# One decoder layer on one core: every chunk of the first matrix as three fp32r products, state-space scans merged, masked spreading on ScalarE

## The chip, the cores and the metric

The kernel runs on one core of a Trainium2 chip. The metric is the device time of one execution in microseconds (us), the median of the runs.

## The reference

264 tokens (256 of a prompt, 8 single-token samples) pass through one hybrid layer. All is fp32.

```python
z = x @ w_in                      # 264 x 2048 by 2048 x 9216
u_a, q_b, f_b, i_b, g_b, gate_a, gate_b = jnp.split(z, SPLIT_POINTS, axis=-1)
# branch A: diagonal complex state space, 64 groups x 64 states, x_t = a x_(t-1) + b u_t along positions
y_a, s5_re_new, s5_im_new = s5_mixer(u_a, ...)          # ends with GELU and a sigmoid GLU
# branch B: gated matrix recurrence, 8 heads, S_t = diag(f_t) S_(t-1) + k_t v_t^T, o_t = S_t^T q_t
y_b, hg_new = hgrn2_mixer(q_b, f_b, i_b, g_b, ...)
merged = sigmoid(gate_a) * (y_a @ w_ba) + sigmoid(gate_b) * (y_b @ w_bb)
h = layer_norm(alpha * x + merged @ w_o)
x_new = layer_norm(alpha * h + hierarchical_moe(h) + sigmoid(h @ w_pg) * (p @ w_pp))
```

## The kernel before

The weights come as chunks of 512 x 512 (1 MB), four in a ring; `w_in` is chunks 0 to 71, followed by the GLU, branch and output matrices up to chunk 107, and then the experts. In chunks 0 to 43 and from 72 on, ScalarE rounds a chunk to fp32r (`hi`), VectorE subtracts it to get the rest (`lo`), and TensorE adds three fp32r products per 128 x 128 tile (48 matmuls per chunk). Chunks 44 to 71 are multiplied as they landed, in whole fp32; the profile records each such product as two matmuls (32 per chunk). The state-space branch runs inside chunks 13 to 50, in 32 steps (two steps per pair of states), each put at a position counted in chunks; the recurrence follows in chunks 51 to 71, in two halves of four heads, each with a third of block levels, then outer products and samples. Each engine runs its program in order: on ScalarE and VectorE the rounding of chunk c+1 stands ahead of chunk c's other work. Two `hi` buffers are freed when TensorE has finished a chunk.

Of the kernel before, what the change touches and what calls it, by code (L numbers as in the profile page):

```python
# [86 lines left out]
SPLIT_IN = 11  # L87


def is_split(n):  # L90
    return n < 4 * SPLIT_IN or n >= N_GLU


def split_count(n):

    return n if n <= 4 * SPLIT_IN else (4 * SPLIT_IN if n <= N_GLU else n - N_GLU + 4 * SPLIT_IN)


def build(nc, t, outs):
# [65 lines left out]
    GA = at("GA", R_GAB, [P, KD, NT])  # L165
    GB = at("GB", R_GAB + KD * NT * 4, [P, KD, NT])
    XH = at("XH", R_GAB, [P, KD, NT], F32R)
    XL = at("XL", R_GAB + KD * NT * 4, [P, KD, NT], F32R)
# [10 lines left out]
    wA = at("wA", R_AR + 49152, [P, 2, 2, T])  # L179
    wB = at("wB", R_AR + 53248, [P, 2, 2, T])  # L180
    assert router_at + 8192 <= sigtmp_at + 2 * NT * 4
    xpair = [at("xpair0", router_at, [P, 2, 2, T]), at("xpair1", router_at + 4096, [P, 2, 2, T])]
# [49 lines left out]
    MH = at("MH", R_Z + ZSZ, [P, KD, NT], F32R)  # L232
# [95 lines left out]
    with ExitStack() as ctx:  # L328
# [25 lines left out]
        xh_done, xt_done = sem("x_high_done"), sem("x_split_done")  # L354
# [10 lines left out]
        fin_read = sem("s5_last_columns_read")  # L365
        yt_ready, gelu_done = sem("y_ready"), sem("gelu_done")
# [59 lines left out]
        def s5_time(tau):  # L426

            return 13 + 1.3 * tau if tau < 24 else 43.75 + 0.75 * (tau - 23)
# [5 lines left out]
        for i in range(NST // 2):  # L434
            fin_at.setdefault(min(int(s5_time(2 * i + 1) + 1.5), S5_END), []).append(i)
        s5_pe = {}
# [129 lines left out]
        def _(pe):  # L566
# [38 lines left out]
            def dense_chunk(n, blk, nk, kq, last_kq, xh, xl, xraw, slot, hslot, ahead=None):  # L605

                for m in range(4):
                    if ahead is not None:
                        ahead(m)
                    if kq == 0 and blk >= 1:  # L610
                        pe.wait_ge(acc_read[m], blk)
                    for k in range(nk):
                        cols = slice(k * 512 + m * 128, k * 512 + (m + 1) * 128)
                        first, stop = kq == 0 and k == 0, last_kq and k == nk - 1
                        kx = kq * nk + k
                        if xh is None:
                            ins = mm(bank[m][:, 0:NT], raw[:, slot, cols], xraw[:, kx], first, stop)
                        else:
                            ins = mm3(bank[m][:, 0:NT], hi[:, hslot, cols], lo[:, slot, cols],
                                      xh[:, kx], xl[:, kx], first, stop)  # L620
                    if last_kq and m < 3:
                        ins.then_inc(acc_ready, 1)
# [144 lines left out]
            for c in range(N_GLU):  # L767
# [66 lines left out]
                if c < 4:  # L834
                    pe.wait_ge(xt_done, 4 * c + 4)
                if is_split(c):
                    pe.wait_ge(lo_done, split_count(c) + 1)
                    dense_chunk(c, c // 4, 4, c % 4, c % 4 == 3, XH, XL, None, c % RD, split_count(c) % RH,
                                steps_of_quarter)
                else:  # L840
                    pe.wait_ge(landed[c % RD], 16 * (c // RD + 1))
                    dense_chunk(c, c // 4, 4, c % 4, c % 4 == 3, None, None, XT, c % RD, 0, steps_of_quarter)

            def dense(n0, n1, blk0, kqs, xh, xl, after=None, parts=(0, 0)):
                for n in range(n0, n1):
# [3 lines left out]
                    pe.wait_ge(lo_done, split_count(n) + 1)  # L849
                    dense_chunk(n, blk, 4, kq, kq == kqs - 1, xh, xl, None, n % RD, split_count(n) % RH)  # L850
# [393 lines left out]
        def _(sp):  # L1244
# [39 lines left out]
            def slot_free(c):  # L1284
# [9 lines left out]
                elif c < 4:  # L1294
                    sp.wait_ge(a_lo, 9)
# [89 lines left out]
        def _(pool):  # L1385
# [3 lines left out]

            for k in range(KD):  # L1390
                side_read(pool, ("x", k))
                nc.gpsimd.tensor_tensor(XL[:, k, :], XT[:, k, :], XH[:, k, :].bitcast(F32),
                                        ALU.subtract).then_inc(xt_done, 1)
# [84 lines left out]
        def _(act):  # L1478
# [16 lines left out]
            def high(n):  # L1495

                s = split_count(n)
                act.wait_ge(landed[n % RD], 16 * (n // RD + 1))
                if s >= RH:
                    prev = n - RH if n - RH >= N_GLU or n < N_GLU else 4 * SPLIT_IN - RH + (n - N_GLU)  # L1500
                    act.wait_ge(chunk_used, prev + 1)
                nc.scalar.activation(hi[:, s % RH, :], raw[:, n % RD, :], ACT.Copy).then_inc(hi_done, 1)  # L1502

            def hgrn(hg, p):
# [11 lines left out]
                if p == 8:  # L1516
                    for c in range(2):
                        b, read = side(("k", hg, c))
                        nc.scalar.activation(ktok[:, c].rearrange("p h v -> p (h v)"), b[:, :],
                                             ACT.Copy).then_inc(read, 1)  # L1520
                if p == 9:
                    b, read = side(("S", hg, 0))
                    nc.scalar.activation(S0[:, :, :].rearrange("p h v -> p (h v)"), b[:, :],
                                         ACT.Copy).then_inc(read, 1)
                if what == "sample":
# [13 lines left out]

            def bulk(xh, xraw, ready):  # L1540
# [4 lines left out]
            for c in range(N_GLU):  # L1545
                blk = c // 4
                if c + 1 < 4 * SPLIT_IN:
                    high(c + 1)
# [17 lines left out]
                if c == 7:  # L1566
                    b, read = side("s")
                    nc.scalar.activation(sT[:, :, :].rearrange("p r n -> p (r n)"), b[:, :], ACT.Copy).then_inc(
                        read, 1)
                for i in fin_at.get(c, []):  # L1570
# [13 lines left out]
                if c == N_GLU - 1:  # L1584
                    high(N_GLU)
                if c % 4 == 3:
                    for m in range(4):
# [6 lines left out]
                        if z == 5 and j == 0:  # L1594
                            act.wait_ge(chunk_used, 4 * SPLIT_IN)
                        dst = (U, Q, FG, IV, G)[z][:, j] if z < 5 else (
                            GA[:, J - 5 * KW] if J < 5 * KW + KD else GB[:, J - 5 * KW - KD])
# [5 lines left out]
            for n in range(N_GLU, N_END):  # L1603
# [5 lines left out]
                if N_BA < n <= N_O and n % 2 == 0:  # L1609
                    js = slice(4 * ((n - N_BA) // 2 - 1), 4 * ((n - N_BA) // 2))  # L1610
                    bulk(MH[:, js, :], GA[:, js, :], (a_raw, 2 + (n - N_BA) // 2))
# [188 lines left out]
        def _(dve):  # L1800
# [18 lines left out]
            def low(n):  # L1819

                s = split_count(n)
                dve.wait_ge(hi_done, s + 1)
                v.tensor_tensor(lo[:, n % RD, :], raw[:, n % RD, :], hi[:, s % RH, :].bitcast(F32),  # L1823
                                ALU.subtract).then_inc(lo_done, 1)

            v.memset(ones[:, :], 1.0).then_inc(s_ones, 1)

            for k in range(KD):
                b, read = side(("x", k))
                dve.wait_ge(xh_done, k + 1)  # L1830
                v.tensor_copy(XT[:, k, :], b[:, 0:NT]).then_inc(read, 1)
# [142 lines left out]
            def s5(tau):  # L1974
# [5 lines left out]
                def four(z):  # L1980
                    return z.rearrange("p r (h t) -> p (r h) t", h=2)

# [3 lines left out]
                def scans(h):  # L1986
                    hs = slice(h * HALF, (h + 1) * HALF)
                    for q in range(2):
                        m = mag[:, 2 * i + q:2 * i + q + 1].to_broadcast([P, HALF])
                        for ri in range(2):  # L1990
                            init = 0.0 if h == 0 else x[:, q, ri, HALF - 1:HALF]
                            link(v.tensor_tensor_scan(wA[:, q, ri, hs], m, wA[:, q, ri, hs], init,  # L1992
                                                      ALU.mult, ALU.add))
                    settle()

                def turn_back(h):
                    hs = slice(h * HALF, (h + 1) * HALF)
                    link(v.tensor_tensor(x[:, :, :, hs], wA[:, :, :, hs], tab(Pr), ALU.mult))  # L1998
                    link(v.tensor_tensor(wB[:, :, :, hs], wA[:, :, :, hs], tab(Pi), ALU.mult))  # L1999
                    settle()  # L2000
                    link(v.tensor_tensor(x[:, :, 0, hs], x[:, :, 0, hs], wB[:, :, 1, hs], ALU.subtract))  # L2001
                    return v.tensor_tensor(x[:, :, 1, hs], x[:, :, 1, hs], wB[:, :, 0, hs], ALU.add)
# [842 lines left out]
```

## Time and profile before

| what | us |
|---|---|
| median of 3 runs (lowest, highest) | 1416.13 (1415.57, 1417.81) |
| span of the profiled execution | 1412.7 |
| first and last start of chunk 0 to 43's first product | 23.2, 330.1 |
| first and last start of the whole-fp32 products | 332.4, 606.1 |
| VectorE busy in 385-420, 420-455, 455-490 | 28.68, 19.03, 13.13 |
| VectorE busy in 490-525, 525-560, 560-595 | 30.50, 19.03, 13.14 |
| mean of one `hi` on ScalarE, one 256-element combine of a step, one masked spreading on VectorE | 1.914, 0.419 to 0.426, 1.220 |

TensorE is busy for 93% of the span, VectorE for 54%, ScalarE for 27%. The stretch that the change touches ends near 607 us; the span's last part is the experts, where the chain of work that ended last has transfers of expert weights in it. In 385 to 595 us the VectorE figures come twice, once per half of the recurrence (105 us each); 44 chunks take 23.2 to 330 us, 6.97 us each.

### The profile page before, as it was taken

The numbers are of one execution on the slowest core, as the hardware profiler recorded it, in microseconds if no ns is written. First come the engines' busy times: TensorE is split into PE (matmuls) and PEld (weight loads), VectorE is DVE, ScalarE is ACT, GpSimd is POOL, SyncE is SP. The second block draws the span as 40 slices with busy tenths as digits, with TensorE's granted clock in tenths as the row PEclk, the third lists the DMA queues.
The fourth block names the chain that finished last, engine by engine and source line by source line (L and its number), as shares of the span: only waits on it lengthen the run. The fifth ranks groups of instructions, "written<-read, shape, count | busy, mean of one in ns | idle before, by whom it ended". The sixth has DMA issues, their size and how long they took to land.

```text
span 1412.7 us, 21557 instructions
## 1 busy us (share of the span) xinstructions
PE 1310.7 (93%) x8981; PEld 1022.8 (72%) x8981; DVE 756.8 (54%) x1254; ACT 376.9 (27%) x553; POOL 100.4 (7%) x116
## 2 busy tenths in 40 slices
PE   7999999999999999999999999999988999997674
PEld 5999999998788888799999985664634654653231
DVE  3889989898785385365674465112042123130227
ACT  3433333331110210353343354410012023022121
POOL 3750000000010100100100001000000000020000
PEclk9999999999999999999999999999999999998987
DMA  9444444444343633645654588999999899999993
GB/s 247 157 150 149 150 149 150 150 149 142 125 146 101 212 129 103 216 149 188 190 176 152 186 325 316 402 369 405 407 409 407 336 338 398 403 404 409 409 406 141
DMA packets 141342, 351.36 MB, mean 249 GB/s; under 512 B 21104, under 2 KB 22752, under 8 KB 141240
## 3 DMA queue, kind: packets, MB, share of 16 engines
q1 hardware_dynamic: 137432, 339.43, 66.1%
q0 software_dynamic: 3808, 10.50, 2.3%
q8 instruction: 73, 1.20, 0.3%
q14 instruction: 29, 0.24, 0.1%
HBM read 342.65 MB, written 7.18 MB: 248 GB/s over the span
## 4 chain that ended last, share of the span: by engine, by line
PE 71%; DVE 13%; DMA 9%; issue 3%; ACT 2%; SPq 1%; POOL 0%; DVEq 0%; ACTq 0%
PE bank L583 68%; DMA mslot<-in_w_exp_up 5%; DMA mslot<-in_w_exp_down 3%; DVE lo L1823 2%; DVE wA L1992 2%; ACT hi L1502 1%; PE bank L598 1%; DVE xpair L1998 1%; DVE wB L1999 1%; SPq L1332 1%; DVE atok L2653 1%; DVE xpair L2001 1%; DVE wA L2011 1%; DVE wB L2011 1%; DMA out<-Sf 0%
## 5 line engine op out<-in xcount | busy, mean ns | idle before, releaser
L1823 DVE TENSOR_TENSOR lo<-raw,hi 128x2048 fp32r<-128x2048 f32 x79 | 185.9, 2354 | 109.9 <-ACT hi L1502 109.5
L1502 ACT ACTIVATE hi<-raw 128x2048 fp32r<-128x2048 f32 x79 | 151.2, 1914 | 251.4 <-PE bank L583 251.4
L583 PE MATMUL bank<-XH,hi 128*128 128x264 f32 x704 | 205.5, 292 | 10.2 <-DVE lo L1823 6.0
L583 PE MATMUL bank<-XT,raw 128*128 128x264 f32 x896 | 212.5, 391 | 0.8 <-ACT GA L1599 0.8
L583 PE MATMUL bank<-XL,hi 128*128 128x264 f32 x704 | 201.3, 286 | 0.0
L583 PE MATMUL bank<-XH,lo 128*128 128x264 f32 x704 | 200.2, 284 | 0.0
L583 PEld LDWEIGHTS bank<-XT,raw 128*128 128x128 f32 x896 | 167.4, 191 | 32.0 <-issue 4.1
L583 PE MATMUL bank<-mslot,Xg 128*32 128x512 f32 (+1 forms) x1024 | 140.5, 636 | 30.5 <-DMA mslot<-in_w_exp_up 30.5
L583 PEld LDWEIGHTS bank<-XH,hi 128*128 128x128 f32 x704 | 133.6, 190 | 17.1 <-issue 8.7
L583 PEld LDWEIGHTS bank<-XL,hi 128*128 128x128 f32 x704 | 133.7, 190 | 0.0
L583 PEld LDWEIGHTS bank<-XH,lo 128*128 128x128 f32 x704 | 133.4, 189 | 0.0
L583 PEld LDWEIGHTS bank<-mslot,Xg 128*32 128x32 f32 (+1 forms) x1024 | 38.3, 119 | 108.4 <-issue 107.4
L583 PE MATMUL bank<-HT,mslot 128*128 128x264 f32 x512 | 116.6, 387 | 0.0
L583 PEld LDWEIGHTS bank<-HT,mslot 128*128 128x128 f32 x512 | 96.5, 190 | 19.0 <-issue 2.5
L2684 DVE SCALAR_TENSOR_TENSOR hid<-bank,combg,gsil 128x256 f32<-128x256 f32 x9 | 4.4, 484 | 179.7 <-ACT gsil L1730 179.5
L2653 DVE TENSOR_TENSOR atok<-atok,bank 128x512 f32<-128x512 f32 (+1 forms) x105 | 64.6, 673 | 60.2 <-PE bank L583 60.2
L583 PE MATMUL bank<-mslot,hidT 128*32 128x512 f32 (+1 forms) x448 | 66.2, 680 | 19.6 <-DMA mslot<-in_w_exp_down 19.6
L583 PE MATMUL bank<-MH,hi 128*128 128x264 f32 x256 | 73.1, 286 | 0.0
L583 PE MATMUL bank<-ML,hi 128*128 128x264 f32 x256 | 72.8, 284 | 0.0
L583 PE MATMUL bank<-MH,lo 128*128 128x264 f32 x256 | 72.4, 283 | 0.0
L583 PEld LDWEIGHTS bank<-mslot,hidT 128*32 128x32 f32 (+1 forms) x448 | 18.6, 127 | 61.3 <-issue 60.8
L1702 ACT ACTIVATE Xg<-bank,ln 128x256 f32<-128x256 f32 (+1 forms) x80 | 39.0, 540 | 72.8 <-PE bank L583 72.7
(440 smaller groups left out, 2116.9 us busy)
## 6 DMA issues: line engine op xcount, KB each, us to landing
raw<-in_w_in SPq DMA_DIRECT2D x72, 1024.0 KB, 5.1
mslot<-in_w_exp_gate SPq DMA_DIRECT2D x128, 512.0 KB, 10.3
mslot<-in_w_exp_up SPq DMA_DIRECT2D x128, 512.0 KB, 12.0
mslot<-in_w_exp_down SPq DMA_DIRECT2D x60, 1024.0 KB, 14.0
raw<-in_w_out SPq DMA_DIRECT2D x16, 1024.0 KB, 5.0
mslot<-in_w_ple_gate SPq DMA_DIRECT2D x16, 1024.0 KB, 14.3
raw<-in_w_branch_b SPq DMA_DIRECT2D x8, 1024.0 KB, 5.0
raw<-in_w_branch_a SPq DMA_DIRECT2D x8, 1024.0 KB, 5.1
```

The costliest lines, as they stand in the source:

```text
L583: return nc.tensor.matmul(out, w, x, start=start, stop=stop)
L598: last = nc.tensor.transpose(b[:, t0:t0 + tn], xtok[0:tn, tt, k * 128:(k + 1) * 128], ident[0:tn, 0:tn])
L1332: sp.dma_start(dst.rearrange("p (k f) -> p k f", k=4), src[:, 4 * s:4 * s + 4, :]).then_inc(m_land[lane(c)], 16)
L1502: nc.scalar.activation(hi[:, s % RH, :], raw[:, n % RD, :], ACT.Copy).then_inc(hi_done, 1)
L1702: last = nc.scalar.activation(Xg[:, k, 0:n], b[:, cs], ACT.Identity, bias=ln1[:, 1, k:k + 1], scale=ln1[:, 0, k:k + 1])
L1823: v.tensor_tensor(lo[:, n % RD, :], raw[:, n % RD, :], hi[:, s % RH, :].bitcast(F32), ALU.subtract).then_inc(lo_done, 1)
L1992: link(v.tensor_tensor_scan(wA[:, q, ri, hs], m, wA[:, q, ri, hs], init, ALU.mult, ALU.add))
L1998: link(v.tensor_tensor(x[:, :, :, hs], wA[:, :, :, hs], tab(Pr), ALU.mult))
L1999: link(v.tensor_tensor(wB[:, :, :, hs], wA[:, :, :, hs], tab(Pi), ALU.mult))
L2001: link(v.tensor_tensor(x[:, :, 0, hs], x[:, :, 0, hs], wB[:, :, 1, hs], ALU.subtract))
L2011: last = v.tensor_tensor(four(z[:, q]), bu, tb[:, 2 * i + q, :].unsqueeze(1).to_broadcast([P, 4, HALF]), ALU.mult)
L2653: v.tensor_tensor(atok[0:tn, tt, cs], atok[0:tn, tt, cs], b[0:tn, :], ALU.add).then_inc(read, 1)
```

## The change

All 72 chunks of `w_in` now go through `hi`, `lo` and three products; the whole-fp32 path is gone. So `x` is kept as its two halves, the low one written by VectorE from PSUM (before: a copy on VectorE and a subtraction on GpSimd), and put together again in four additions later, while the branch products run. Buffers move: half of the gates lies where recurrence inputs were, behind waits. The state-space scans of a pair of states, four of 128 elements for each half of the positions, become one of 512, with decay rows made by ScalarE whose zeros restart the scan, and the carry added to the first elements ahead of the second one. Steps stand 1.15 chunks apart throughout (before 1.3, then 0.75), and the recurrence starts at chunk 50. The masked spreading of the samples' values moves from one operation on VectorE to eight on ScalarE.

```diff
@@ -84,16 +84,6 @@
 N_IN, N_GLU, N_BB, N_BA, N_O, N_END = 0, 72, 76, 84, 92, 108
-SPLIT_IN = 11
-
-
-def is_split(n):
-    return n < 4 * SPLIT_IN or n >= N_GLU
-
-
-def split_count(n):
-
-    return n if n <= 4 * SPLIT_IN else (4 * SPLIT_IN if n <= N_GLU else n - N_GLU + 4 * SPLIT_IN)
...
@@ -162,10 +152,20 @@
     FG = at("FG", R_Z + 2 * ZSZ, [P, KW, NT])
     IV = at("IV", R_Z + 3 * ZSZ, [P, KW, NT])
     G = at("G", R_Z + 4 * ZSZ, [P, KW, NT])
-    GA = at("GA", R_GAB, [P, KD, NT])
-    GB = at("GB", R_GAB + KD * NT * 4, [P, KD, NT])
-    XH = at("XH", R_GAB, [P, KD, NT], F32R)
-    XL = at("XL", R_GAB + KD * NT * 4, [P, KD, NT], F32R)
+    GA = at("GA", R_GAB + KD * NT * 4, [P, KD, NT])
+    GBL = at("GBL", router_at, [P, 4, NT])
+    assert router_at + 4 * NT * 4 <= sigtmp_at
+
+    def GB(J):
+
+        return (IV, FG, Q, GBL)[J // 4][:, J % 4, :]
+
+    def GB4(blk):
+
+        return (IV, FG, Q, GBL)[blk][:, 0:4, :]
+
+    XH = at("XH", R_XT, [P, KD, NT], F32R)
+    XL = at("XL", R_GAB, [P, KD, NT], F32R)
     raw = at("raw", R_RAW, [P, RD, 2048])
     lo = at("lo", R_RAW, [P, RD, 2048], F32R)
     hi = at("hi", R_HI, [P, RH, 2048], F32R)
...
@@ -176,9 +176,11 @@
     CT = at("CT", R_AR + 40960, [P, 2, KW, 128])
-    wA = at("wA", R_AR + 49152, [P, 2, 2, T])
-    wB = at("wB", R_AR + 53248, [P, 2, 2, T])
+    wA = at("wA", R_AR + 49152, [P, 2, 2, 2, HALF])
+    wB = at("wB", R_AR + 53248, [P, 2, 2, 2, HALF])
     assert router_at + 8192 <= sigtmp_at + 2 * NT * 4
+    magz = at("magz", R_AR + 57344, [P, 2, 2, HALF])
+    onesz = at("onesz", R_AR + 59392, [P, HALF])
     xpair = [at("xpair0", router_at, [P, 2, 2, T]), at("xpair1", router_at + 4096, [P, 2, 2, T])]
...
@@ -229,7 +231,7 @@
     YBL = at("YBL", R_AR + 5 * ZSZ, [P, KW, NT], F32R)
-    MH = at("MH", R_Z + ZSZ, [P, KD, NT], F32R)
+    MH = at("MH", R_Z, [P, KD, NT], F32R)
...
@@ -425,7 +428,7 @@
 
-            return 13 + 1.3 * tau if tau < 24 else 43.75 + 0.75 * (tau - 23)
+            return 13 + 1.15 * tau
...
@@ -433,6 +436,9 @@
             fin_at.setdefault(min(int(s5_time(2 * i + 1) + 1.5), S5_END), []).append(i)
+        decay_at = {12: [0]}
+        for i in range(1, NST // 2):
+            decay_at.setdefault(int(s5_time(2 * i - 1) + 1e-6) + 1, []).append(i)
...
@@ -613,11 +619,8 @@
                         kx = kq * nk + k
-                        if xh is None:
-                            ins = mm(bank[m][:, 0:NT], raw[:, slot, cols], xraw[:, kx], first, stop)
-                        else:
-                            ins = mm3(bank[m][:, 0:NT], hi[:, hslot, cols], lo[:, slot, cols],
-                                      xh[:, kx], xl[:, kx], first, stop)
+                        ins = mm3(bank[m][:, 0:NT], hi[:, hslot, cols], lo[:, slot, cols],
+                                  xh[:, kx], xl[:, kx], first, stop)
...
@@ -832,22 +835,18 @@
                             hgrn(hg, p)
 
                 if c < 4:
-                    pe.wait_ge(xt_done, 4 * c + 4)
-                if is_split(c):
-                    pe.wait_ge(lo_done, split_count(c) + 1)
-                    dense_chunk(c, c // 4, 4, c % 4, c % 4 == 3, XH, XL, None, c % RD, split_count(c) % RH,
-                                steps_of_quarter)
-                else:
-                    pe.wait_ge(landed[c % RD], 16 * (c // RD + 1))
-                    dense_chunk(c, c // 4, 4, c % 4, c % 4 == 3, None, None, XT, c % RD, 0, steps_of_quarter)
+                    for k in range(4 * c, 4 * c + 4):
+                        stored(("x", k))
+                pe.wait_ge(lo_done, c + 1)
+                dense_chunk(c, c // 4, 4, c % 4, c % 4 == 3, XH, XL, c % RD, c % RH, steps_of_quarter)
 
             def dense(n0, n1, blk0, kqs, xh, xl, after=None, parts=(0, 0)):
                 for n in range(n0, n1):
                     kq, blk = (n - n0) % kqs, blk0 + (n - n0) // kqs
                     if n - n0 < parts[1]:
                         pe.wait_ge(a_lo, parts[0] + kq)
-                    pe.wait_ge(lo_done, split_count(n) + 1)
-                    dense_chunk(n, blk, 4, kq, kq == kqs - 1, xh, xl, None, n % RD, split_count(n) % RH)
+                    pe.wait_ge(lo_done, n + 1)
+                    dense_chunk(n, blk, 4, kq, kq == kqs - 1, xh, xl, n % RD, n % RH)
                     if after is not None and kq == 1 and blk > blk0:
                         after(blk - blk0 - 1)
                 if after is not None:
...
@@ -1292,6 +1291,7 @@
                 elif c < 4:
+                    sp.wait_ge(x_whole, 4)
                     sp.wait_ge(a_lo, 9)
...
@@ -1386,11 +1386,6 @@
                 return x[0, :, h].rearrange("b k v -> k b v")
-
-            for k in range(KD):
-                side_read(pool, ("x", k))
-                nc.gpsimd.tensor_tensor(XL[:, k, :], XT[:, k, :], XH[:, k, :].bitcast(F32),
-                                        ALU.subtract).then_inc(xt_done, 1)
...
@@ -1494,12 +1489,10 @@
             def high(n):
 
-                s = split_count(n)
                 act.wait_ge(landed[n % RD], 16 * (n // RD + 1))
-                if s >= RH:
-                    prev = n - RH if n - RH >= N_GLU or n < N_GLU else 4 * SPLIT_IN - RH + (n - N_GLU)
-                    act.wait_ge(chunk_used, prev + 1)
-                nc.scalar.activation(hi[:, s % RH, :], raw[:, n % RD, :], ACT.Copy).then_inc(hi_done, 1)
+                if n >= RH:
+                    act.wait_ge(chunk_used, n - RH + 1)
+                nc.scalar.activation(hi[:, n % RH, :], raw[:, n % RD, :], ACT.Copy).then_inc(hi_done, 1)
...
@@ -1518,10 +1511,13 @@
                                              ACT.Copy).then_inc(read, 1)
+                    spread(hg, 0)
                 if p == 9:
                     b, read = side(("S", hg, 0))
                     nc.scalar.activation(S0[:, :, :].rearrange("p h v -> p (h v)"), b[:, :],
                                          ACT.Copy).then_inc(read, 1)
+                if what == "outer" and hh + 1 < HG:
+                    spread(hg, hh + 1)
                 if what == "sample":
...
@@ -1537,6 +1533,17 @@
+            def spread(hg, hh):
+
+                if hh == 0:
+                    side_read(act, ("sv", hg))
+                else:
+                    act.wait_ge(misc_ready, misc["ou", hg, hh - 1, 1][0] + 1)
+                for s in range(NB):
+                    last = nc.scalar.activation(svblk[:, s, :], svq[:, hh * 128:(hh + 1) * 128].bitcast(F32),
+                                                ACT.Copy, scale=maskQ[:, s:s + 1])
+                last.then_inc(h_blk, 1)
+
             def bulk(xh, xraw, ready):
...
@@ -1544,8 +1551,7 @@
                 blk = c // 4
-                if c + 1 < 4 * SPLIT_IN:
-                    high(c + 1)
+                high(c + 1)
                 if c == 1:
                     act.wait_ge(ang_ready, 1)
...
@@ -1567,6 +1573,15 @@
                         read, 1)
+                for i in decay_at.get(c, []):
+                    if i == 0:
+                        act.wait_ge(s_ones, 2)
+                        side_read(act, "bus")
+                    else:
+                        act.wait_ge(xt_ready, 2 * i)
+                    for q in range(2):
+                        nc.scalar.activation(magz[:, q], onesz[:, :].unsqueeze(1).to_broadcast([P, 2, HALF]), ACT.Copy,
+                                             scale=mag[:, 2 * i + q:2 * i + q + 1]).then_inc(mag_ready, 1)
                 for i in fin_at.get(c, []):
...
@@ -1591,10 +1604,16 @@
                             act.wait_ge(blk_ready, 2)
-                        if z == 5 and j == 0:
-                            act.wait_ge(chunk_used, 4 * SPLIT_IN)
+                        if J == 5 * KW + KD:
+                            act.wait_ge(misc_ready, misc["sv", 0][0] + 1)
+                        if J == 5 * KW + KD + 4:
+                            act.wait_ge(h_new, HG)
+                        if J == 5 * KW + KD + 8:
+                            act.wait_ge(misc_ready, misc["os", 0, HG - 1][0] + 1)
+                        if J == 5 * KW + KD + 12:
+                            act.wait_ge(h_scread, 32)
                         dst = (U, Q, FG, IV, G)[z][:, j] if z < 5 else (
-                            GA[:, J - 5 * KW] if J < 5 * KW + KD else GB[:, J - 5 * KW - KD])
+                            GA[:, J - 5 * KW] if J < 5 * KW + KD else GB(J - 5 * KW - KD))
                         func = {0: ACT.Copy, 1: ACT.Silu, 3: ACT.Copy, 4: ACT.Silu}
                         nc.scalar.activation(dst, src, func[z] if z in func else ACT.Sigmoid).then_inc(
...
@@ -1608,6 +1627,8 @@
                     js = slice(4 * ((n - N_BA) // 2 - 1), 4 * ((n - N_BA) // 2))
+                    if n == N_BA + 2:
+                        act.wait_ge(a_lo, 5)
                     bulk(MH[:, js, :], GA[:, js, :], (a_raw, 2 + (n - N_BA) // 2))
...
@@ -1818,17 +1839,19 @@
 
-                s = split_count(n)
-                dve.wait_ge(hi_done, s + 1)
-                v.tensor_tensor(lo[:, n % RD, :], raw[:, n % RD, :], hi[:, s % RH, :].bitcast(F32),
+                dve.wait_ge(hi_done, n + 1)
+                v.tensor_tensor(lo[:, n % RD, :], raw[:, n % RD, :], hi[:, n % RH, :].bitcast(F32),
                                 ALU.subtract).then_inc(lo_done, 1)
 
             v.memset(ones[:, :], 1.0).then_inc(s_ones, 1)
+            link(v.memset(onesz[:, :], 1.0))
+            settle()
+            v.memset(onesz[:, 0:1], 0.0).then_inc(s_ones, 1)
 
             for k in range(KD):
                 b, read = side(("x", k))
                 dve.wait_ge(xh_done, k + 1)
-                v.tensor_copy(XT[:, k, :], b[:, 0:NT]).then_inc(read, 1)
+                v.tensor_tensor(XL[:, k, :], b[:, 0:NT], XH[:, k, :].bitcast(F32), ALU.subtract).then_inc(read, 1)
...
@@ -1977,46 +2000,48 @@
                 pair = slice(2 * i, 2 * i + 2)
                 x = xpair[i % 2]
 
-                def four(z):
-                    return z.rearrange("p r (h t) -> p (r h) t", h=2)
-
                 def tab(tb):
                     return tb[:, pair, :].unsqueeze(2).to_broadcast([P, 2, 2, HALF])
 
                 def scans(h):
-                    hs = slice(h * HALF, (h + 1) * HALF)
-                    for q in range(2):
-                        m = mag[:, 2 * i + q:2 * i + q + 1].to_broadcast([P, HALF])
-                        for ri in range(2):
-                            init = 0.0 if h == 0 else x[:, q, ri, HALF - 1:HALF]
-                            link(v.tensor_tensor_scan(wA[:, q, ri, hs], m, wA[:, q, ri, hs], init,
-                                                      ALU.mult, ALU.add))
+                    if h == 0:
+                        dve.wait_ge(mag_ready, 2 * i + 2)
+                    else:
+                        for q in range(2):
+                            first = wA[:, 1, q, :, 0:1]
+                            link(v.scalar_tensor_tensor(out=first, in0=x[:, q, :, HALF - 1:HALF],
+                                                        scalar=mag[:, 2 * i + q:2 * i + q + 1], in1=first,
+                                                        op0=ALU.mult, op1=ALU.add))
+                        settle()
+                    w = wA[:, h].rearrange("p q r t -> p (q r t)")
+                    link(v.tensor_tensor_scan(w, magz[:, :, :, :].rearrange("p q r t -> p (q r t)"), w, 0.0,
+                                              ALU.mult, ALU.add))
                     settle()
 
                 def turn_back(h):
                     hs = slice(h * HALF, (h + 1) * HALF)
-                    link(v.tensor_tensor(x[:, :, :, hs], wA[:, :, :, hs], tab(Pr), ALU.mult))
-                    link(v.tensor_tensor(wB[:, :, :, hs], wA[:, :, :, hs], tab(Pi), ALU.mult))
+                    link(v.tensor_tensor(x[:, :, :, hs], wA[:, h], tab(Pr), ALU.mult))
+                    link(v.tensor_tensor(wB[:, h], wA[:, h], tab(Pi), ALU.mult))
                     settle()
-                    link(v.tensor_tensor(x[:, :, 0, hs], x[:, :, 0, hs], wB[:, :, 1, hs], ALU.subtract))
-                    return v.tensor_tensor(x[:, :, 1, hs], x[:, :, 1, hs], wB[:, :, 0, hs], ALU.add)
+                    link(v.tensor_tensor(x[:, :, 0, hs], x[:, :, 0, hs], wB[:, h, :, 1], ALU.subtract))
+                    return v.tensor_tensor(x[:, :, 1, hs], x[:, :, 1, hs], wB[:, h, :, 0], ALU.add)
 
                 if not second:
                     for q in range(2):
                         dve.wait_ge(bu_ready, 2 * i + q + 1)
-                        bu = bank[4 + q][:, :].rearrange("p (r t) -> p r t", r=4)
+                        bu = bank[4 + q][:, :].rearrange("p (r h t) -> p h r t", r=2, h=2)
                         if i and q == 0:
                             dve.wait_ge(xt_ready, 2 * i)
                         for z, tb in ((wA, Pr), (wB, Pi)):
-                            last = v.tensor_tensor(four(z[:, q]), bu,
-                                                   tb[:, 2 * i + q, :].unsqueeze(1).to_broadcast([P, 4, HALF]),
-                                                   ALU.mult)
+                            last = v.tensor_tensor(z[:, :, q], bu,
+                                                   tb[:, 2 * i + q, :].unsqueeze(1).unsqueeze(1).to_broadcast(
+                                                       [P, 2, 2, HALF]), ALU.mult)
                             if z is wA:
                                 link(last)
                         last.then_inc(bu_read, 1)
                     dve.wait_ge(bu_read, 2 * i + 2)
-                    link(v.tensor_tensor(wA[:, :, 0], wA[:, :, 0], wB[:, :, 1], ALU.add))
-                    link(v.tensor_tensor(wA[:, :, 1], wA[:, :, 1], wB[:, :, 0], ALU.subtract))
+                    link(v.tensor_tensor(wA[:, :, :, 0], wA[:, :, :, 0], wB[:, :, :, 1], ALU.add))
+                    link(v.tensor_tensor(wA[:, :, :, 1], wA[:, :, :, 1], wB[:, :, :, 0], ALU.subtract))
                     settle()
                     scans(0)
                     return
...
@@ -2103,17 +2128,6 @@
                         bank[4 + n % 2][:, :].rearrange("p (q t) -> p q t", q=4)).then_inc(h_scread, 1)
-
-            def spread(hg, hh):
-
-                if hh == 0:
-                    side_read(dve, ("sv", hg))
-                else:
-                    dve.wait_ge(misc_ready, misc["ou", hg, hh - 1, 1][0] + 1)
-                v.tensor_tensor(svblk[:, :, :],
-                                svq[:, hh * 128:(hh + 1) * 128].bitcast(F32).unsqueeze(1).to_broadcast([P, NB, 128]),
-                                maskQ.unsqueeze(2).to_broadcast([P, NB, 128]),
-                                ALU.mult).then_inc(h_blk, 1)
...
@@ -2163,8 +2177,6 @@
                     scores(hg, p)
-                if p == 8:
-                    spread(hg, 0)
                 if p == 9:
...
@@ -2195,8 +2207,6 @@
                     v.memset(told, 0.0).then_inc(h_new, 1)
-                    if hh + 1 < HG:
-                        spread(hg, hh + 1)
                 if p == "mean":
...
@@ -2219,8 +2229,7 @@
             for c in range(N_GLU):
-                if c + 1 < 4 * SPLIT_IN:
-                    low(c + 1)
+                low(c + 1)
                 if c == 0:
...
@@ -2496,11 +2503,17 @@
                     v.memset(told, 0.0).then_inc(a_raw, 1)
+                if N_BB <= n < N_BB + 4:
+                    js = slice(4 * (n - N_BB), 4 * (n - N_BB) + 4)
+                    if n == N_BB:
+                        dve.wait_ge(chunk_used, N_GLU)
+                    v.tensor_tensor(XT[:, js, :], XH[:, js, :].bitcast(F32), XL[:, js, :].bitcast(F32),
+                                    ALU.add).then_inc(x_whole, 1)
                 if N_BB <= n < N_BA and n % 2 == 1:
                     for m in range(4):
                         J = 4 * ((n - N_BB) // 2) + m
                         summed(dve, BLK_BB + J // 4, m)
-                        v.tensor_tensor(GB[:, J, :], bank[m][:, 0:NT], GB[:, J, :], ALU.mult).then_inc(
+                        v.tensor_tensor(GB(J), bank[m][:, 0:NT], GB(J), ALU.mult).then_inc(
                             acc_read[m], 1)
...
@@ -2512,7 +2525,7 @@
                         dve.wait_ge(acc_read[m], BLK_BA + blk + 1)
-                    v.tensor_tensor(GA[:, js, :], GA[:, js, :], GB[:, js, :], ALU.add).then_inc(a_raw, 1)
+                    v.tensor_tensor(GA[:, js, :], GA[:, js, :], GB4(blk), ALU.add).then_inc(a_raw, 1)
                 if N_O + 4 < n < N_END and (n - N_O) % 4 == 1:
...
@@ -2520,6 +2533,8 @@
                         summed(dve, BLK_O + J // 4, m)
+                        if J == 0:
+                            dve.wait_ge(x_whole, 4)
                         v.scalar_tensor_tensor(out=XT[:, J, :], in0=XT[:, J, :], scalar=ALPHA,
                                                in1=bank[m][:, 0:NT], op0=ALU.mult, op1=ALU.add).then_inc(
```

## Rows read from the trace of the kernel before

**Rows 1.** Timeline, TensorE: start, length, operation; whole-fp32 chunks in the recurrence.

```profile
426.73 5.51 PE L583 MATMUL bank<-XT,raw 128*128 128x264 f32 x24
432.07 1.95 PE L583 MATMUL bank<-qt,kt 128*128 128x128 f32 x16
```

**Rows 2.** Windows: stretch, busy us by engine; last: TensorE clock, DMA share, GB/s.

```profile
280.00:315.00 35.00, 34.36 (x282) 32.55 (x282) 32.18 (x51) 11.34 (x11) 0.00 (x0) 1.00 0.47 154
...
490.00:525.00 35.00, 33.72 (x201) 29.07 (x195) 30.50 (x55) 6.31 (x11) 1.64 (x2) 1.00 0.44 149
...
630.00:665.00 35.00, 35.00 (x290) 35.00 (x290) 19.54 (x21) 13.14 (x9) 1.25 (x2) 1.00 0.56 190
```

**Rows 3.** Groups by line of VectorE in the state-space stage, 140 to 315 us.

```profile
L1823 DVE TENSOR_TENSOR lo<-raw,hi 128x2048 fp32r<-128x2048 f32 x26 | 59.5, 2289 | 13.0 <-ACT hi L1502 12.8
L1992 DVE TENSOR_TENSOR_SCAN wA<-mag,xpair,wA 128x128 f32<-128x128 f32 x40 | 16.1, 465 | 0.4
L1998 DVE TENSOR_TENSOR xpair<-wA,Pr 128x512 f32<-128x512 f32 x20 | 13.8, 688 | 0.3
```

More of the change, by code:

```diff
@@ L352, in build @@
         chain = sem("vector_chain")
-        xh_done, xt_done = sem("x_high_done"), sem("x_split_done")
+        xh_done, x_whole = sem("x_high_done"), sem("x_whole_again")
         a_hi, a_lo, a_raw = sem("act_high"), sem("act_low"), sem("act_raw")
@@ L365, in build @@
         fin_read = sem("s5_last_columns_read")
+        mag_ready = sem("s5_decay_rows_ready")
         yt_ready, gelu_done = sem("y_ready"), sem("gelu_done")
@@ L603, in _, with dense_chunk @@
                 pe.wait_ge(misc_read[b], uses[b])
-            def dense_chunk(n, blk, nk, kq, last_kq, xh, xl, xraw, slot, hslot, ahead=None):
+            def dense_chunk(n, blk, nk, kq, last_kq, xh, xl, slot, hslot, ahead=None):
                 for m in range(4):
@@ L1583, in _ @@
                             bulk(YGH[:, 4 * i:4 * i + 4, :], U[:, 4 * i:4 * i + 4, :], (gelu_done, 1))
-                if c == N_GLU - 1:
-                    high(N_GLU)
                 if c % 4 == 3:
@@ L2271, in _ @@
                                             ALU.subtract).then_inc(a_lo, 1)
-                if c == N_GLU - 1:
-                    low(N_GLU)
             dve.wait_ge(a_hi, 3)
```

## The prediction

> TensorE sets the pace of the first matrix. Before, the whole-word products of chunks 44 to 71 put 24 matmuls into 5.34 us [rows 1], 0.22 us each and 7.1 us for a chunk's 32. Three-product chunks alone put 290 into 35 us [rows 2], 0.121 us each and 5.8 us for 48. So 28 chunks lose 1.3 us of TensorE each, 37 us in all.
>
> Not all of it can come through, because each of these chunks now also needs 1.9 us of ScalarE for the high half and 2.3 us of VectorE for the low half [rows 3], and both run in order. In the state-space stage it is busy 32.2 of 35 us already, with TensorE at 34.4 [rows 2], and its only real idle is for ScalarE's high halves, which wait for TensorE. The steps come closer, 1.15 for 1.3 chunks. By the 256- and 512-element operations (0.42 and 0.69 us, so about 0.15 us fixed), four scans of up to 0.47 us [rows 3] become one of an estimated 1.3 us, 0.3 us less per step after the small carries. I put a chunk there at 7.15 us, TensorE-bound with small waits: some 264 us for chunks 13 to 49, where chunks 13 to 50 took 280 (31 of 6.97 us, then 332 to 396 us); the fiftieth goes to the recurrence.
>
> The recurrence has two halves of 105 us. Its opening third holds 30.5 us of VectorE work in 35 [rows 2]; with four low halves that is about 40 us, so there VectorE takes over and the gain is lost. The later two thirds, which lose the spreading to ScalarE, should fall to 32 us each. A half stays at 104 us with half a chunk more in it. The start gains about 1 us, since VectorE makes the low half of x itself. Sum: 16 + 2 + 1, about 19 us off, near 1397 us.
>
> The strongest way to the other side: ScalarE's and VectorE's in-order waits chain high half, low half and recurrence step, the last 28 chunks run at 10.5 us instead of 9.8, and the time is about 1435 us.
>
> I predict 1397 us, range 1382 to 1410; faster 0.86, same 0.04, slower 0.10.

## The result and the profile after

The changed kernel takes 1446.45 us (median; 1445.15 to 1453.76) against 1416.97 us before (four runs of each): slower by 2.1%, ratio 1.0209 with a 95% interval of 1.0178 to 1.0241. The span of the profiled execution went from 1412.7 to 1443.9 us.

The page after (span; engines; TensorE's granted clock in 40 slices; the groups that answer to the split chunks):

```profile
span 1443.9 us, 22587 instructions
PE 1295.7 (90%) x9429; PEld 1034.1 (72%) x9429; DVE 807.4 (56%) x1216; ACT 459.4 (32%) x677; POOL 87.9 (6%) x100
PEclk9999999999899989999999999999999999998887
L1843 DVE TENSOR_TENSOR lo<-raw,hi 128x2048 fp32r<-128x2048 f32 x107 | 248.7, 2325 | 165.6 <-ACT hi L1495 165.1
L1495 ACT ACTIVATE hi<-raw 128x2048 fp32r<-128x2048 f32 x107 | 204.9, 1915 | 345.3 <-PE bank L589 345.3
```

TensorE is busy for 15 us less than before, and yet the span is 31 us longer: the time went into waits. `lo` waits for `hi` for 165 us (109.5 us before, when fewer chunks were split), and `hi` for TensorE for 345 us (251.4 us before), that is for one of its two buffers.

Windows after (columns as in [rows 2]): the same stage of the state-space steps, a stretch of the recurrence, and a stretch of pure three-product chunks:

```profile
280.00:315.00 35.00, 33.16 (x278) 30.89 (x279) 31.36 (x41) 15.33 (x20) 0.00 (x0) 1.00 0.40 133
490.00:525.00 35.00, 25.80 (x193) 23.09 (x194) 17.49 (x29) 11.29 (x19) 4.31 (x5) 0.80 0.50 167
...
700.00:735.00 35.00, 35.00 (x291) 35.00 (x290) 21.80 (x21) 12.59 (x9) 6.55 (x10) 1.00 0.62 189
```

Pure chunks run as before (291 matmuls in 35 us). In the recurrence TensorE stands idle for 9 of 35 us from 490 us on, while VectorE is busy for half of the stretch only, and the granted clock falls to 0.80.

The whole-fp32 products of [rows 1] are gone. VectorE's groups by line from 140 to 315 us answer to [rows 3]:

```profile
L1843 DVE TENSOR_TENSOR lo<-raw,hi 128x2048 fp32r<-128x2048 f32 x24 | 54.9, 2289 | 8.4 <-ACT hi L1495 8.1
L2017 DVE TENSOR_TENSOR_SCAN wA<-magz,wA 128x512 f32<-128x512 f32 x21 | 25.7, 1224 | 0.7
L2023 DVE TENSOR_TENSOR xpair<-wA,Pr 128x512 f32<-128x512 f32 x21 | 14.4, 688 | 0.3
```

One operation costs what it did, and one merged scan takes 1.22 us.

By the starts of each chunk's first matmul, the span splits so (us; each row is a difference of two starts in the trace):

| stage | before | after |
|---|---|---|
| up to chunk 0 | 23.2 | 23.6 |
| chunks 0 to 12 | 91.1 | 91.5 |
| chunks 13 to 47 | 253.1 | 257.9 |
| chunks 48 and 49 | 19.6 | 35.4 |
| chunks 50 to 71 | 220.4 | 229.1 |
| the rest | 805.3 | 806.4 |

Nearly all of the loss, 29 of 31 us, lies in chunks 13 to 71, and half of it in the two chunks where the state-space stage ends and the recurrence is about to begin. Split at chunk 44 instead, where the kernel before went over to whole fp32: chunks 13 to 43, three products in both kernels, take 227.9 us for 218.2, and chunks 44 to 71 take 294.5 us for 275.0.

TensorE's waits from 370 to 640 us after (engine, line, whom it waited for: us in total, times, longest):

```profile
PE bank L686 <- DVE kk L2158: 11.9, 2, 6.4
PE bank L589 <- DVE Sc L2127: 9.6, 6, 2.9
PE bank L589 <- DVE rr L2216: 8.5, 2, 4.8
PE bank L589 <- DVE xpair L2027: 5.9, 1, 5.9
PE bank L589 <- DVE flagf L2209: 5.0, 2, 2.5
```

The same view of the kernel before, 370 to 610 us, begins with:

```profile
PE bank L583 <- DVE rr L2206: 1.6, 1, 1.6
PE bank L683 <- DVE kk L2144: 1.3, 1, 1.3
```

TensorE does not wait for `lo` in these rows: it waits for steps of the recurrence, and once for the last pair of states (`xpair`). Why those are late shows in VectorE's timeline (start, length, operation, in brackets the idle time before it and who ended it), at the recurrence's beginning, ahead of chunk 50:

```profile
390.17 0.06 DVE L2272 MEMSET flagf<- 128x1 f32 x1
398.27 2.29 DVE L1843 TENSOR_TENSOR lo<-raw,hi 128x2048 fp32r<-128x2048 f32 x1 [8.04 <-ACT hi L1495]
400.48 0.19 DVE L1864 RECIPROCAL oml<-lbraw 128x8 f32<-128x8 f32 x1
...
401.31 1.40 DVE L2155 TENSOR_SCALAR FG<-FG,oml,lb 128x264 f32<-128x264 f32 x4
402.75 0.71 DVE L2158 TENSOR_SCALAR kk<-FG 128x1056 f32<-128x1056 f32 x1
```

in ScalarE's, for the high half that this low half needs:

```profile
396.33 1.91 ACT L1495 ACTIVATE hi<-raw 128x2048 fp32r<-128x2048 f32 x1 [11.23 <-PE bank L589]
```

and in the chain of work that ended last, over the same time (start, us, what):

```profile
389.37 6.87 PE bank L589 x48
...
396.33 1.92 ACT hi L1495
...
401.31 1.41 DVE FG L2155 x4
402.75 0.72 DVE kk L2158
...
403.51 1.87 PE bank L686 x8
```

VectorE stands idle for 8.04 us in front of the low half of chunk 51, with the whole first step of the recurrence behind it, which needs nothing of that chunk. The low half waits for the high half, the high half for the buffer that chunk 49 holds, so it starts when TensorE has finished chunk 49. TensorE meanwhile needs that step's `kk` ahead of chunk 50's own products, and stands from 397.1 to 403.5 us. The Trainium skill, "PSUM — Partial Sum Buffer", section "Engine vs sequencer instructions", says that the queues of ScalarE and VectorE are strictly first in, first out; by that rule the step cannot overtake, and the trace agrees, with its 8.04 us of idle time ahead of ready work.

### The profile page after: what moved, and what is told of

The parts are those of the page before. It is cut to its first block, busy times and chain, and to the rows that moved or that the text cites. A ratio compares the mean times of both kernels' runs of the same rounds, so it can differ in the third digit from the quotient of the medians.

```text
span 1443.9 us, 22587 instructions
## 1 busy us (share of the span) xinstructions
PE 1295.7 (90%) x9429; PEld 1034.1 (72%) x9429; DVE 807.4 (56%) x1216; ACT 459.4 (32%) x677; POOL 87.9 (6%) x100
## 4 chain that ended last, share of the span: by engine, by line
PE 61%; DVE 19%; DMA 9%; issue 6%; ACT 4%; SPq 1%; POOL 0%; DVEq 0%; ACTq 0%
PE bank L589 58%; DMA mslot<-in_w_exp_up 4%; DMA mslot<-in_w_exp_down 4%; DVE lo L1843 3%; ACT hi L1495 3%; DVE wA L2017 2%; DVE xpair L2023 2%; DVE wB L2024 1%; DVE wA L2036 1%; DVE wB L2036 1%; DVE xpair L2026 1%; PE bank L604 1%; DVE xpair L2027 1%; SPq L1332 1%; DVE atok L2668 1%
## 5 line engine op out<-in xcount | busy, mean ns | idle before, releaser
L589 PE MATMUL bank<-XH,hi 128*128 128x264 f32 x1152 | 342.1, 297 | 11.2 <-DVE lo L1858 3.9
L1843 DVE TENSOR_TENSOR lo<-raw,hi 128x2048 fp32r<-128x2048 f32 x107 | 248.7, 2325 | 165.6 <-ACT hi L1495 165.1
L589 PE MATMUL bank<-XL,hi 128*128 128x264 f32 x1152 | 333.0, 289 | 0.0
L589 PE MATMUL bank<-XH,lo 128*128 128x264 f32 x1152 | 331.4, 288 | 0.0
L1495 ACT ACTIVATE hi<-raw 128x2048 fp32r<-128x2048 f32 x107 | 204.9, 1915 | 345.3 <-PE bank L589 345.3
L589 PEld LDWEIGHTS bank<-XH,hi 128*128 128x128 f32 x1152 | 222.9, 194 | 23.4 <-issue 15.3
L589 PEld LDWEIGHTS bank<-XL,hi 128*128 128x128 f32 x1152 | 222.9, 193 | 0.4
L589 PEld LDWEIGHTS bank<-XH,lo 128*128 128x128 f32 x1152 | 222.1, 193 | 0.0
L2676 DVE TENSOR_TENSOR outl<-bank,outh 128x512 fp32r<-128x512 f32 x36 | 23.9, 681 | 48.1 <-ACT outh L1740 48.1
L589 PE MATMUL bank<-outh,SelT 128*128 128x512 f32 (+1 forms) x108 | 47.2, 437 | 2.2 <-DVE outl L2676 2.2
```

The costliest lines, as they stand in the source:

```text
L589: return nc.tensor.matmul(out, w, x, start=start, stop=stop)
L1495: nc.scalar.activation(hi[:, n % RH, :], raw[:, n % RD, :], ACT.Copy).then_inc(hi_done, 1)
L1843: v.tensor_tensor(lo[:, n % RD, :], raw[:, n % RD, :], hi[:, n % RH, :].bitcast(F32), ALU.subtract).then_inc(lo_done, 1)
L2676: v.tensor_tensor(outl[:, nb % 2, :], bank[nb][:, :], outh[:, nb % 2, :].bitcast(F32), ALU.subtract).then_inc(out_low, 1)
```

## Experiments

The theory: with two buffers for high halves, `low(c+1)` on VectorE cannot run before TensorE has finished chunk c-1, and the step of chunk c stands behind it; so VectorE can never be ahead, and each step that TensorE needs early in a chunk costs a wait (called order below). Rivals: VectorE simply has too much work there (amount); ScalarE has, since the spreading moved to it; or the rest of the change (closer steps, merged scans) costs the time. Ratios are to the kernel before, measured beside each run.

**A third buffer for the high halves.**

```diff
+    hi2 = at("hi2", R_GAB + 8 * NT * 4, [P, 2048], F32R)
+
+    def high_of(n):
+
+        s = n % 3 if n < N_GLU else n % RH
+        return hi2[:, :] if s == 2 else hi[:, s, :]
...
-                if n >= RH:
-                    act.wait_ge(chunk_used, n - RH + 1)
+                ring_of = 3 if n < N_GLU else RH
+                if n >= ring_of:
+                    act.wait_ge(chunk_used, n - ring_of + 1)
```

> The changed kernel with a third buffer for the high halves in chunks 0 to 71 (it lies on the upper half of x's low half, so for eight of the sixteen 128-row blocks of x the low half of another block is used). All instructions of every engine stay; only a high half may now be made while the two chunks before it are still in use. Order theory (with two buffers, the low half of chunk c+1 waits until TensorE has finished chunk c-1, and chunk c's recurrence or state-space step stands behind it on VectorE, so TensorE waits for the step): TensorE's waits of 33 us in the recurrence and 13 us at its start mostly go, with most of the 44 us at half clock; near 1405 us, not above 1420. Amount theory (VectorE has more work than TensorE in those chunks, so order is no matter): within 5 us of the changed kernel, 1441 to 1451 us.

Measured: 1414.7 us, ratio to the kernel before 0.9974 (0.9962 to 0.9986), where the changed kernel has 1.0209: all of the loss is gone with every operation of VectorE and ScalarE still there. The time is under the bound of 1420 us that the order theory set, and 10 us above the 1405 us that it named. VectorE at the recurrence's beginning:

```profile
383.11 2.29 DVE L1854 TENSOR_TENSOR lo<-raw,hi 128x2048 fp32r<-128x2048 f32 x1
...
386.99 1.90 DVE L2166 TENSOR_SCALAR FG<-FG,oml,lb 128x264 f32<-128x264 f32 x4
388.93 0.71 DVE L2169 TENSOR_SCALAR kk<-FG 128x1056 f32<-128x1056 f32 x1
```

The low half has no idle time in front of it, and `kk` starts 5.8 us after it; in the two-buffer kernel `kk` started 12.6 us after VectorE had ended the stage before, at 390.17 us. TensorE's waits from 366 to 606 us:

```profile
PE bank L599 <- DVE rr L2227: 8.5, 2, 4.8
PE bank L599 <- DVE xpair L2038: 5.2, 1, 5.2
PE bank L599 <- DVE Sc L2138: 3.5, 5, 1.8
...
PE bank L599 <- DVE flagf L2220: 2.2, 2, 1.1
...
PE bank L696 <- DVE kk L2169: 1.8, 1, 1.8
```

The waits for `kk`, `Sc` and `flagf`, 26.5 us with two buffers, are 7.5 us; those for `rr` and `xpair` stay. Chunks 13 to 47, 48 and 49, and 50 to 71 take 254.4, 27.1 and 211.9 us (257.9, 35.4 and 229.1 us with two buffers). In 366 to 606 us low halves still wait 34.1 us for high halves (58.8 us in 370 to 640 us with two buffers), so the third buffer loosens the order and does not remove it. The amount theory, which said 1441 to 1451 us, falls as the explanation of the loss.

**Chunks 50 to 71 in whole fp32 again.**

```diff
+WHOLE = range(50, 72)
...
+                        if n in WHOLE:
+                            ins = mm(bank[m][:, 0:NT], raw[:, slot, cols], xh[:, kx].bitcast(F32), first, stop)
+                            continue
...
-                pe.wait_ge(lo_done, c + 1)
+                if c in WHOLE:
+                    pe.wait_ge(landed[c % RD], 16 * (c // RD + 1))
+                else:
+                    pe.wait_ge(lo_done, done_before(c) + 1)
...
-                high(c + 1)
+                if c + 1 not in WHOLE:
+                    high(c + 1)
...
-                low(c + 1)
+                if c + 1 not in WHOLE:
+                    low(c + 1)
```

> The changed kernel with chunks 50 to 71 multiplied in whole fp32 again, by the high half of x (x's low half is left out there), without high and low halves of these weights; everything else of the change stays. Both theories: the waits of TensorE for VectorE in the recurrence go, 22 chunks at 7.1 us and 60 us of recurrence products make 217 us for 229, and the wait of 13 us around chunk 49 goes in part: near 1424 us. A third theory, that the loss comes from the rest of the change (closer steps, merged scans, spreading on ScalarE), says no less than 1440 us.

Measured: 1430.03 us, ratio 1.0085 (1.0065 to 1.0105), and 218.8 us for chunks 50 to 71, 27.5 us for 48 and 49, 259.1 us for 13 to 47. The time is 6 us above the 1424 us expected. The three products of the last 22 chunks cost 1.2% net, although TensorE alone is faster with them. The third theory's 1440 us is ruled out for the loss as a whole, but chunks 13 to 49, which this kernel shares with the changed one, take 286.6 us where they took 272.7 us before: that part of the loss stays.

**No low halves in chunks 50 to 71.**

```diff
+NOLOW = range(50, 72)
...
+                        if n in NOLOW:
+                            wh = hi[:, hslot, cols]
+                            mm(bank[m][:, 0:NT], wh, xh[:, kx], first, False)
+                            mm(bank[m][:, 0:NT], wh, xl[:, kx], False, False)
+                            ins = mm(bank[m][:, 0:NT], wh, xl[:, kx], False, stop)
+                            continue
...
-                low(c + 1)
+                if c + 1 not in NOLOW:
+                    low(c + 1)
```

> The changed kernel in which chunks 50 to 71 have no low halves: VectorE's subtraction is left out there, and the third product takes the high half of the weights and the low half of x once more, so TensorE and ScalarE do what they did. It bounds what the subtraction costs, by order and amount together: the recurrence falls from 229 us towards the 188 us that TensorE alone needs, and the start loses its wait: near 1400 us by both theories. If the third buffer alone comes within 10 us of this time, it was the order; if it stays at 1446 us, the amount. If this run stays above 1435 us, neither: then ScalarE's high halves and their buffers hold the pace.

Measured: 1416.94 us, ratio 0.9989 (0.9972 to 1.0005); chunks 50 to 71 take 200.9 us, 48 and 49 still 33.0 us. Expected was about 1400 us. The total is within 10 us of the third buffer's 1414.7 us, which was to speak for order. But the two gain in different places: without the low halves, chunks 50 to 71 fall by 28 us and chunks 13 to 49 by 2 us; with the third buffer, by 17 and 12 us. So the equal totals do not tell order from amount; leaving a low half out takes away its work and what it holds up behind it. On ScalarE the copies still stand behind high halves. At the recurrence's beginning TensorE now waits 5.04 us for `vtok`, and ScalarE's timeline shows why:

```profile
395.24 1.91 ACT L1511 ACTIVATE hi<-raw 128x2048 fp32r<-128x2048 f32 x1 [11.11 <-PE bank L596]
...
398.47 1.96 ACT L1608 ACTIVATE U<-U 128x2112 f32<-128x2112 f32 x1
400.34 1.07 ACT L1518 ACTIVATE vtok<-bank 128x512 f32<-128x512 f32 x2
```

It is the same coupling on the other engine: 11.11 us idle ahead of a high half whose buffer is held, with the GELU and `vtok` behind it.

**The spreading back on VectorE.**

```diff
-                for s in range(NB):
-                    last = nc.scalar.activation(svblk[:, s, :], svq[:, hh * 128:(hh + 1) * 128].bitcast(F32),
-                                                ACT.Copy, scale=maskQ[:, s:s + 1])
-                last.then_inc(h_blk, 1)
...
+                v.tensor_tensor(svblk[:, :, :],
+                                svq[:, hh * 128:(hh + 1) * 128].bitcast(F32).unsqueeze(1).to_broadcast([P, NB, 128]),
+                                maskQ.unsqueeze(2).to_broadcast([P, NB, 128]),
+                                ALU.mult).then_inc(h_blk, 1)
```

> The changed kernel with the masked spreading back on VectorE, one operation of 1.2 us for the eight on ScalarE. Order theory: the eight operations delay the next high half only where TensorE waits for it, at two places of a half or so; 1440 to 1450 us. Rival theory, that ScalarE's queue has become the limit (28 tenths of its time is now spent, against 27 before, and 21.6 of 35 us in the stretch of the outer products): 10 us or more are won, below 1437 us.

Measured: 1443.05 us, ratio 1.0170 (1.0149 to 1.0191), which overlaps the interval of the changed kernel. (The first two shares in the expectation's bracket are wrong: in the changed kernel ScalarE is busy for 32% of the span, 27% before.) Eight ScalarE operations of 0.39 us each for one VectorE operation of 1.22 us are at most a few us of the loss. The rival's bound, below 1437 us, is not met: the spreading has not made ScalarE's queue the limit.

**Third buffer and no low halves in chunks 50 to 71**, the two edits above together.

> Third buffer for the high halves in chunks 0 to 71 and, beside it, no low halves in chunks 50 to 71 (the third product takes the high half of the weights and the low half of x once more; for eight of the sixteen blocks of x the low half of another block is used). It completes the square: 1446 us with two buffers, 1415 with three, 1417 without the low halves. In the run with three buffers the chain that ended last runs nearly through VectorE alone in the block levels (390 to 431 us). If the amount of VectorE's work is what is left there, the recurrence falls from 212 us to about 195 and the time to about 1397 us. If order alone was at work, the low halves cost nothing once the buffer is there and the time stays within 5 us of 1415.

Measured: 1403.47 us, ratio 0.9893 (0.9871 to 0.9914); chunks 50 to 71 take 198.1 us. With the buffer there, the low halves of those chunks still cost 0.8% (0.9974 to 0.9893), about 11 us. The time lies nearer the 1397 us expected if the amount of VectorE's work is what is left than the 1415 us expected if order were all. The chain that ended last with three buffers and low halves shows VectorE's work in the block levels, with hardly a wait between its operations:

```profile
418.81 2.17 DVE lo L1854
420.97 0.81 DVE qt L2101 x4
421.78 0.82 DVE kt L2109 x4
422.62 0.70 DVE SS L2122
423.35 0.70 DVE PP L2125
...
425.43 2.17 DVE lo L1854
```

The two effects overlap: the buffer alone saves 32 us, leaving the low halves out alone 30 us, both together 43 us.

## Why the prediction was wrong

The prediction was 1397 us, faster by 19 us; the kernel became slower by 30 us. The main cause: with two buffers for the high halves, VectorE's work for a chunk stands in line behind a low half that must wait for TensorE, so TensorE in turn waits for VectorE. A third such buffer, with every operation kept, took the kernel from 1446 to 1415 us. Taken point by point:

- **TensorE's saving, 1.3 us in each of 28 chunks: right as a rate, not as a sum.** Whole-fp32 chunks had run 24 matmuls in 5.34 us, pure three-product chunks run 291 in 35 us: 7.1 and 5.8 us a chunk, both at the higher clock. But TensorE's busy time over the span fell by 15 us, from 1310.7 to 1295.7 us, and not by 37 us. Its clock was at the lower level for some 45 us in chunks 48 to 71, where it had been for under 5 us; an estimate from these two figures makes that at most 20 of the missing 22 us.
- **VectorE's amount of work in the recurrence: right in size.** The prediction put a half of the recurrence at 104 us, with 40 us in its opening third, where VectorE and its low halves set the pace, and 32 us in each of the others. With two buffers the halves take 120.1 and 108.9 us. With a third buffer for the high halves and all else equal they take 107.1 and 104.8 us; without the low halves as well, 101.3 and 96.8 us, so the low halves cost 6 and 8 us there, much like the 8 us that 40 is above 32.
- **The step that failed: that VectorE can do its work whenever it has time for it.** The prediction compared busy times in each stretch and let the larger set the pace: chunks 13 to 49 TensorE-bound with small waits at 264 us, chunks 50 to 71 at two halves of 104 us. They took 293 and 229 us, and these 50 us are the whole miss. The new low half of chunk c+1 stands ahead of chunk c's step in VectorE's queue, and with two buffers it cannot start until TensorE has finished chunk c-1, plus 1.9 us for the high half. Before the change VectorE could do a step of the recurrence while TensorE still worked on the chunk ahead; now TensorE waits for the high half, the low half and the step, one after the other. A third buffer alone took the time from 1446 to 1415 us (ratio to the kernel before 0.9974 instead of 1.0209): this coupling is worth more than the whole loss. It takes 12 us off the first of the two terms and 17 us off the second, which is then 4 us from its forecast.
- **The prediction named this as its strongest rival** (chained in-order waits, 10.5 us for each of the last 28 chunks instead of 9.8, 1435 us) and gave it a chance of 0.10 in all for slower. Measured: 294.5 us for the last 28 chunks, 10.5 each, for 275.0 us before; the other 10 us of the loss lie in chunks 13 to 43, which the rival left alone. The chance was too low: that the `hi` buffers are two and that `low(c+1)` stands first in VectorE's program could be read from the kernel.
- **The state-space stage was mis-sized as well.** Of the 29 us that chunks 13 to 49 took over the forecast, the third buffer brings 12 back. What stays is 254.4 us for chunks 13 to 47 (7.27 us each, for 7.15 forecast) and 27.1 us for 48 and 49. In these two TensorE waits 5.2 us for the last pair of states, which VectorE finishes late although it works without a break from 360 to 380 us, and runs at half clock for some 10 us. In chunks 13 to 43, three products in both kernels, 27 steps begin where 24 did; with the third buffer these chunks still take 224.3 us for 218.2, and VectorE is busy for 216.0 us of them, before for 200.8. That points to the closer steps on a VectorE near its limit, but no run put the old spacing back, so how much is theirs stays open.
- **The merged scan: right.** One scan of 512 takes 1.22 us (forecast 1.3), for four of 0.41 to 0.47 us. The multiply and the low half cost what they did (0.69 and 2.29 us). None of this decided anything.
- **The spreading on ScalarE: no limit.** Put back on VectorE, the kernel took 1443 us, with an interval that overlaps the changed kernel's.
- **The gain of 1 us at the start did not come**: chunk 0 begins at 23.6 us, before at 23.2 us.

TensorE's saving taken in full would have made 1417 - 37 = 1380 us. The third buffer alone reaches 1415 us; leaving out the low halves of chunks 50 to 71 (their third product then takes the high half again) reaches 1417 us by itself and 1403.5 us beside the buffer. The two overlap, 32 and 30 us alone and 43 us together, so the 43 us cannot be shared out between the order of VectorE's work and its amount in one way only. The 23 us that remain to 1380, most of them in the state-space stage and at its end, no run took apart.

## What to carry to other kernels

When a stage gets a preparation that runs a chunk ahead on an in-order engine, ask what that preparation waits for, and what stands behind it in the queue: the busy shares did not show it here. A ring of two high-half buffers tied each step to the end of the chunk before, and one buffer more was worth 32 us, beside the 37 us of arithmetic that the change was to save. (That buffer lay over half of `x`'s low half, so it shows what the coupling costs and is no finished kernel.) Even so the kernel was then only 0.3% faster than before. Such a chain reads in the trace as an engine idle ahead of its own ready work, while the engine it feeds waits for that work.

## What the runs showed of the hardware

TensorE's clock fell with the waits. Windows of the changed kernel around the turn from the state-space stage to the recurrence (length; busy us of TensorE, its weight loads, VectorE, ScalarE and GpSimd; granted clock; DMA share; GB/s):

```profile
379.00:385.00 6.00, 0.09 (x2) 0.09 (x4) 5.83 (x13) 2.02 (x2) 0.00 (x0) 0.69 0.52 176
...
405.00:415.00 10.00, 10.00 (x72) 10.00 (x71) 7.86 (x11) 2.32 (x5) 0.00 (x0) 0.82 0.00 0
```

TensorE had stood for nearly all of 379 to 385 us, and again from 397 to 403 us, waiting for VectorE; the granted clock was at its lower level (1.2 of 2.4 GHz) in parts of both and of the stretches behind them, where TensorE was busy throughout. There, at 405 us, the recurrence's 16 products of `Q` and `kk` took 3.56 us, for 1.95 us at the higher level in the kernel before. By the windows of the stages, (1 - clock) times the length, doubled, gives the time at the lower level:

```profile
373.00:408.00 35.00, 21.75 (x150) 19.61 (x149) 24.71 (x39) 12.79 (x13) 5.93 (x9) 0.76 0.42 144
408.00:529.00 121.00, 101.83 (x823) 96.78 (x823) 82.75 (x149) 46.51 (x87) 7.85 (x9) 0.93 0.40 133
529.00:637.50 108.50, 94.56 (x784) 90.56 (x783) 76.05 (x139) 44.17 (x82) 6.09 (x7) 0.95 0.38 129
```

About 45 us in chunks 48 to 71 (17, 17 and 11), against under 5 us before; with the third buffer it is about 27 us. At half speed 45 us hold the work of 22, so at most some 22 us are lost by it, an estimate, and less where TensorE stood idle anyway. No run separates this from the waits that went ahead of it. The Trainium skill, "TensorE: Matmul & The Clock Gate", section "What's actually happening", says that an idle array is throttled to half the clock and released by activity; the trace agrees, with the clock of 0.69 over a stretch in which TensorE was busy for 0.09 of 6 us, and 1.00 again from 424 to 434 us, after it had worked.
